# A Hymba-style decoder step on eight cores: squares and scaling moved from GpSimd to ScalarE and VectorE, warm products regrouped

## The chip, the cores and the metric

The kernel runs on all eight cores of one Trainium2 chip, one launch. Each core owns 128 of the 1024 prompt positions and one of the eight sample sequences (4 tokens), and the cores do not talk to each other. The metric is the device time in microseconds of the slowest core, so the slowest of eight spans counts. A core has TensorE (PE), VectorE (DVE), ScalarE (ACT), GpSimd (POOL) and SyncE (SP, which here only issues DMAs).

## The reference, cut to what matters

```python
# n1 = RMSNorm(x); z = n1 @ W_in -> window attention (q, k, v) and retention (qr, kr, vr, gate)
h = x + W_out[ window_attention ; gated-GroupNorm(retention) ]
mn = rms_norm(mem, g_mem); mk, mv = mn @ w_xk, mn @ w_xv       # memory keys and values
h = h + CrossAttn(RMSNorm(h), mk, mv)                          # 4 heads over 256 memory tokens
h = h + W_down relu(RMSNorm(h) W_up)^2
y = RMSNorm_final(h)

def rms_norm(x, g):
    xf = x.astype(F32)
    y = xf * lax.rsqrt(jnp.mean(xf * xf, axis=-1, keepdims=True) + RMS_EPS)
    return (y * g.astype(F32)).astype(x.dtype)
```

Everything is float32. D is 1024, the hidden width of the last part 4096. Every RMSNorm needs the sum of the squares of its input over the 1024 features.

## The kernel before, in words

Activations lie transposed: features on the 128 partitions, in 8 blocks (KB), tokens along the free axis, T = 132 tokens per core. The weights come in chunks of 1024 x 256 (1 MB each), named in CHUNKS: kv, q0, q1, qr, v0, v1, g0, g1 of W_in, mk0 to mk3 and mv0 to mv3 for the memory, out0 to out3, xq0 to xq3, xo0 to xo3, up0 to up15, dn0_0 to dn3_3. They are loaded by SP into a small ring of homes; the next load of a home waits for the VectorE instruction that last read it.

Float32 products are made of two parts. ScalarE writes the high part of a chunk (`hi(name)`, line 501, whi, float32r, 128x2048 elements), VectorE the rest (`lo(name)`, line 1189, wlo, bfloat16). TensorE multiplies whi with the high and low part of the activations (L744, 16 matmuls of 264 columns) and wlo with a bfloat16 copy (L754, 16 matmuls). VectorE then sums the two halves of the bank pair (`summed`, L1212) and scales by the root of the norm (`by_root`, L1217).

Each engine's order is written out by hand. No scheduler moves anything; an instruction that waits holds all behind it on its engine. Semaphores with counted values tie the engines. Products take turns on two pairs of PSUM banks: `begin(name)` on TensorE waits until the result two places earlier in the order of units has been read (`banks_read`). So the product v0 waits for wt0, which ScalarE reads in `win_pT(0)`, and the product qr waits for ws1, which VectorE reads in `win_bias(1)` (L1279).

In the first third, TensorE alternates between the core's own projections and the retention state of all earlier tokens: `before_keys(n)` (L820) projects 128 earlier tokens to keys, VectorE weights them (pri_kw, L1271), and `before_sum(n)` (L828) adds keys times tokens, for n = 0 to 6. Its order here is: own_keys (L811), before_keys 0 and 1, before_sum 0 and 1, kv, its norm sum, before_keys 2, q0, before_sum 2, win_scores 0, before_keys 3, q1, before_sum 3, win_scores 1 (L839), before_keys 4, qr, before_sum 4, win_turn 0, before_keys 5, v0, before_sum 5, the memory's norm sum "nm", and on to g1, the memory's keys and values with the retention between them, then out, xq, cross attention, xo, up, dn.

VectorE's order around the change: `scaled("q1")`, `win_probs(0)` (L1293, L1295, L1298), two copies to qm, `win_bias(1)` (L1279, L1282 and small ones), `before_keys(4)` (L1261, L1263, L1271), `lo("v0")`, `scaled("qr")`, `win_probs(1)`, `lo("v1")`. ScalarE's: `win_exp(0)`, row squares of block 5, `hi("v0")`, `win_exp(1)` (L568, L570), `hi("v1")`, `hi("g0")`, row squares of block 6 (L532), `win_pT(0)`.

The memory (256 tokens, mem, 128x2048) is loaded by SP. GpSimd squares it (L464), scales it by g_mem (L466) and folds the squares of eight blocks into four (L467); TensorE sums the four with a matrix of ones (L778). GpSimd then issues small stores of kv. mem_sq shares the place of sq.

The residual h is kept in hT. In each of the stages xq (n = 0) and up (n = 1) VectorE adds four pairs of blocks into it (`added`, L1433, L1436), ScalarE writes a scaled high part and a bfloat16 copy of each pair (`residual_pieces`), VectorE the low part (`residual_lo`, L1443), and GpSimd squares each pair and adds the squares of the second and third pair into the first (`squared`, L454, L457), so that TensorE sums only four blocks (`residual_norm`, L778 with ADDED). It does so between two products (`first_two`). The third set (n = 2, the last norm) works alike, with the last square on ScalarE (L716), and GpSimd's L494 scales y.

At the very start TensorE waits for data. To bring its clock up it multiplies a tile of zeros, `still`: WARM products of 256 columns (`keep_busy`, L795), and some more inside own_keys ahead of blocks 2 and 4, while the four quarters of krg (loaded by SP, scaled by VectorE, L1246) and two halves of x come in.

Of the kernel before, what the change touches and what calls it, by code (L numbers as in the profile page):

```python
# [49 lines left out]
N_RAW, N_SPLIT = 4, 3  # L50
WARM = 28

# [131 lines left out]
def layer(nc, io):  # L184
    with ExitStack() as ctx:
# [262 lines left out]
        def _(pool):  # L448
            st = Steps(pool, S("pool_steps"))

            def squared(n, j):

                h, q = hT[:, 2 * j:2 * j + 2, :], sq[:, 2 * j:2 * j + 2, 0:T]
                pool.tensor_tensor(q, h, h, ALU.mult).then_inc(S("h_squared"), 1)  # L454
                if j in (1, 2):
                    pool.wait_ge(S("h_squared"), 6 * n + 2 * j)
                    pool.tensor_tensor(sq[:, 0:2, 0:T], sq[:, 0:2, 0:T], q, ALU.add).then_inc(S("h_squared"), 1)  # L457

            pool.memset(qm[:], 0.0).then_inc(S("qm_zeroed"), 1)

            pool.wait_ge(S("par_loaded"), 16)
            pool.wait_ge(S("mem_loaded"), 16)
            pool.wait_ge(S("norm_summed"), 1)
            pool.tensor_tensor(mem_sq, mem[:], mem[:], ALU.mult).then_inc(S("mem_squared"), 1)  # L464
            pool.wait_ge(S("mem_squared"), 1)
            pool.tensor_tensor(mem[:], mem[:], gain(G_MEM, 0, KB, NM), ALU.mult).then_inc(S("mem_gained"), 1)  # L466
            pool.tensor_tensor(mem_sq[:, 0:4], mem_sq[:, 0:4], mem_sq[:, 4:8], ALU.add).then_inc(S("mem_squared"), 1)  # L467

# [9 lines left out]
            pool.dma_start(io["mem_k"], mkT[:, :, 0:OWN_MEM]).then_inc(S("mem_stored"), 16)  # L478
            for j in range(4):
                pool.wait_ge(S("residual"), 2 * j + 2)  # L480
                squared(0, j)
            pool.wait_ge(S("unit_evacuated"), EV["mv3"])
            pool.dma_start(io["mem_v"], mv[0:OWN_MEM, 0, :]).then_inc(S("mem_stored"), 16)
            for j in range(4):
                pool.wait_ge(S("residual"), 8 + 2 * j + 2)
                pool.wait_ge(S("norm_summed"), 5)
                squared(1, j)
            for j in range(4):
                pool.wait_ge(S("residual"), 16 + 2 * j + 2)
                if j < 3:  # L490
                    pool.wait_ge(S("norm_summed"), 6)
                    squared(2, j)
                k = slice(2 * j, 2 * j + 2)
                pool.tensor_tensor(y[:, k, :], hT[:, k, :], gain(G_FIN, 2 * j, 2, T), ALU.mult).then_inc(S("y_gained"), 1)  # L494

        @block.scalar
        def _(act):
# [83 lines left out]
            before_rows(5)  # L581
            hi("v0")
            win_exp(1)
            hi("v1")
# [55 lines left out]
            def residual_pieces(j, n, g):  # L640

                act.wait_ge(S("residual"), 8 * n + 2 * j + 2)
                for out in (a_hl[:, :, 0, :], a_bf):
                    for k in (2 * j, 2 * j + 1):
                        ins = copy(out[:, k, :], hT[:, k, :], par[:, g * KB + k:g * KB + k + 1])
                    ins.then_inc(S("x_hi"), 1)

            residual_pieces(0, 0, G_X)
# [71 lines left out]
        def _(pe):  # L720
# [79 lines left out]
            def own_keys():  # L800

                b = bank_pair("kr")
                for k in range(KB):
                    if k in (2, 4):
                        keep_busy({2: 16, 4: 6}[k])
                    if k % 2 == 0:
# [250 lines left out]
            def residual_norm(n):  # L1057

                pe.wait_ge(S("h_squared"), 6 * n)
                pe.wait_ge(S("states_made"), 4)  # L1060
                norm_sum(sq, T, ADDED)

# [101 lines left out]
            for m in range(4):  # L1164
                for g in range(4):
# [10 lines left out]
                    mm.then_inc(S("unit_done"), 1)  # L1176
            pe.wait_ge(S("h_squared"), 17)
            norm_sum(sq, T, ADDED, last=lambda: pe.wait_ge(S("last_squared"), 1))

        @block.vector  # L1180
        def _(dve):
# [154 lines left out]
            before_keys(4)  # L1336
            lo("v0")
            scaled("qr", zr[:, 0:2, :], rstd0[:, 0:T])
            win_probs(1)
# [311 lines left out]
```

## Time and profile before

| | us |
|---|---|
| median of 3 runs | 345.93 (344.09 to 364.89) |
| the profiled execution | 345.14 |
| its span on the slowest core (core 2) | 343.4 |
| spans of the eight cores | 337.4 to 343.4 |
| mean granted clock of the eight cores | 0.982 to 0.995 |

Busy shares of the span on core 2: TensorE 94%, VectorE 64%, ScalarE 46%, GpSimd 9%. Of the chain of work that ended last 67% are TensorE and 25% VectorE. HBM is read at 227 GB/s over the span, 76.69 MB.

A row of a timeline gives the start and the duration in us, engine, line, operation, output and inputs, and in square brackets the idle time of the engine just before it and what ended it. A row of the windows gives the stretch, its length, the busy time of PE, PEld (weight loads), DVE, ACT and POOL with the number of instructions, the granted clock, the busy share of the DMA engines and GB/s; the third window row was asked for PE alone. The granted clock is the share of TensorE's full clock of 2.4 GHz; 0.5 is the lower level, 1.2 GHz. The row of core 2 in the profile's list stands for the whole time, as the slowest core sets it.

### The profile page before, as it was taken

To read this page: it belongs to the slowest core of one execution; us is meant where nothing else is said; L and a number is where in the kernel's file an instruction comes from. 1 tells how busy PE (TensorE), PEld (TensorE's weight loads), DVE (VectorE), ACT (ScalarE), POOL (GpSimd) and SP (SyncE) were. 2 spreads that over 40 slices of the span, in tenths; PEclk is the share of its full clock that TensorE was granted. 3 is DMA by queue.
4 is the path that set the end of the run, shared out by engine and by line. 5 is a ranking of instruction groups with operands and counts; after the bars stand their busy time and mean duration, and the time that the engine had idled before them with its cause. 6 is when DMAs were issued, how large, how long until landed. Compare 5 with 4: busy or idle time off the path is not lost.

```text
span 343.4 us, 6405 instructions; the slowest of 8 cores (337.4 to 343.4 us)
## 1 busy us (share of the span) xinstructions
PE 321.5 (94%) x2748; PEld 297.5 (87%) x2748; DVE 219.0 (64%) x299; ACT 158.7 (46%) x231; POOL 30.2 (9%) x36
## 2 busy tenths in 40 slices
PE   7899999599999999999988999987899999999991
PEld 6789988499789899989978799987899999999991
DVE  1545979983689743589999995789999810010104
ACT  1347645082534623553769354878899620000001
POOL 0000006600000000002240000310000000120200
PEclk9999999879999999999999999999999999999997
DMA  6999999960333695313987739999999998883001
GB/s 97 339 290 324 345 388 284 314 224 2 122 124 122 180 318 181 141 42 84 288 287 240 253 122 280 318 324 342 340 334 335 336 351 293 312 257 123 0 2 63
DMA packets 13788, 78.30 MB, mean 228 GB/s; under 512 B 1784, under 2 KB 2304, under 8 KB 5824
## 3 DMA queue, kind: packets, MB, share of 16 engines
q1 hardware_dynamic: 13312, 77.21, 69.2%
q0 software_dynamic: 304, 0.66, 0.6%
q8 instruction: 22, 0.36, 0.4%
q10 hardware_dynamic: 144, 0.03, 0.1%
q14 instruction: 6, 0.05, 0.0%
HBM read 76.69 MB, written 1.33 MB: 227 GB/s over the span
## 4 chain that ended last, share of the span: by engine, by line
PE 67%; DVE 25%; issue 3%; DMA 3%; ACT 1%; SPq 0%; DVEq 0%
PE ps L1174 17%; PE ps L744 15%; DVE wlo L1189 9%; PE ps L754 7%; PE ps L820 6%; PE ps L828 6%; DMA krg<-w_in 3%; PE ps L945 3%; PE ps L946 2%; PE ps L949 2%; DVE a_hl L1443 2%; PE ps L778 1%; PE ps L1115 1%; PE ps L930 1%; DVE small L1293 1%
## 5 line engine op out<-in xcount | busy, mean ns | idle before, releaser
L1189 DVE TENSOR_TENSOR wlo<-raw,whi 128x2048 bf16<-128x2048 f32 x44 | 100.5, 2287 | 6.4 <-ACT whi L501 6.1
L501 ACT ACTIVATE whi<-raw 128x2048 fp32r<-128x2048 f32 (+1 forms) x45 | 84.0, 1871 | 32.6 <-PE ps L754 12.9
L744 PE MATMUL ps<-a_hl,whi 128*128 128x264 f32 x448 | 64.5, 296 | 7.1 <-DVE sc L1279 3.9
L744 PEld LDWEIGHTS ps<-a_hl,whi 128*128 128x128 f32 x448 | 58.2, 193 | 8.8 <-issue 8.4
L1174 PE MATMUL ps<-hid,raw 128*128 128x132 f32 x512 | 57.8, 276 | 0.0
L1174 PEld LDWEIGHTS ps<-hid,raw 128*128 128x128 f32 x512 | 57.7, 190 | 0.0
L1538 DVE TENSOR_TENSOR tmp<-ps,rstd 128x264 f32<-128x264 f32 x4 | 1.7, 432 | 54.2 <-PE ps L1174 54.2
L754 PE MATMUL ps<-a_bf,wlo 128*128 128x132 bf16 x448 | 32.3, 224 | 1.9 <-DVE wlo L1189 1.9
L754 PEld LDWEIGHTS ps<-a_bf,wlo 128*128 128x128 bf16 x448 | 27.0, 99 | 3.9 <-issue 2.3
L716 ACT ACTIVATE sq<-x 128x264 f32<-128x264 f32 x1 | 0.4, 422 | 56.9 <-DVE x L1540 56.9
L820 PE MATMUL ps<-krg,pri_xt 128*128 128x256 f32 x112 | 25.7, 382 | 0.1
L828 PE MATMUL ps<-pri_kw,pri_x 128*128 128x256 f32 x112 | 25.5, 382 | 0.0
L820 PEld LDWEIGHTS ps<-krg,pri_xt 128*128 128x128 f32 x112 | 20.8, 190 | 3.9 <-issue 0.7
L828 PEld LDWEIGHTS ps<-pri_kw,pri_x 128*128 128x128 f32 x112 | 21.0, 192 | 2.6
L454 POOL TENSOR_TENSOR sq<-x 128x264 f32<-128x264 f32 x11 | 9.1, 827 | 123.3 <-DVE x L1540 90.3
L744 PE MATMUL ps<-b_hl,whi 128*128 128x264 f32 x128 | 17.7, 289 | 0.7 <-DVE x L1436 0.6
L744 PEld LDWEIGHTS ps<-b_hl,whi 128*128 128x128 f32 x128 | 16.1, 188 | 1.0 <-issue 1.0
L945 PE MATMUL ps<-mhi,whi 128*128 128x256 f32 x64 | 16.4, 294 | 0.0
L960 PE MATMUL ps<-whi,mhi 128*128 128x256 f32 x64 | 16.2, 293 | 0.0
L946 PE MATMUL ps<-mlo,whi 128*128 128x256 f32 x64 | 15.5, 281 | 0.0
L961 PE MATMUL ps<-whi,mlo 128*128 128x256 f32 x64 | 15.3, 279 | 0.0
L1531 DVE TENSOR_REDUCE tmp<-ps 128x264 f32<-128x528 f32 x16 | 11.1, 702 | 3.2 <-PE ps L754 3.2
(237 smaller groups left out, 428.9 us busy)
## 6 DMA issues: line engine op xcount, KB each, us to landing
raw<-w_up SPq DMA_DIRECT2D x16, 1024.0 KB, 11.3
raw<-w_dn SPq DMA_DIRECT2D x16, 1024.0 KB, 9.6
raw<-w_in SPq DMA_DIRECT2D x7, 1024.0 KB, 10.1
raw<-w_mk SPq DMA_DIRECT2D x4, 1024.0 KB, 10.7
raw<-w_mv SPq DMA_DIRECT2D x4, 1024.0 KB, 6.2
raw<-w_out SPq DMA_DIRECT2D x4, 1024.0 KB, 6.1
raw<-w_xq SPq DMA_DIRECT2D x4, 1024.0 KB, 8.4
raw<-w_xo SPq DMA_DIRECT2D x4, 1024.0 KB, 6.2
```

The costliest lines, as they stand in the source:

```text
L501: return act.activation(out, in_, ACT.Copy, scale=scale)
L744: pe.matmul(ps[:, b + m, 0:w], whi[:, s, k, m * P:(m + 1) * P], hl[:, k0 + k].rearrange("p a t -> p (a t)"), start=first and k == 0, stop= ...
L754: mm = pe.matmul(ps[:, b + m, 0:w], wlo[:, s, k, m * P:(m + 1) * P], bf[:, k0 + k, :], start=False, stop=last and k == KB - 1, skip_group_ ...
L820: mm = pe.matmul(ps[:, bank_pair(f"pk{n}"), 0:RH * RQ], pri_xt[n % 3][:, k, :], krg[:, k, :], start=k == 0, stop=k == KB - 1)
L828: mm = pe.matmul(ps[:, 4 + f // 2, f % 2 * 2 * P:(f % 2 + 1) * 2 * P], pri_x[n % 4][:, f * P:(f + 1) * P], pri_kw[n % 2][:], start=n == 0 ...
L945: pe.matmul(ps[:, b, 0:NM], w, mhi[:, k, :], start=k == 0, stop=False)
L946: pe.matmul(ps[:, b, 0:NM], w, mlo[:, k, :], start=False, stop=False)
L960: pe.matmul(ps[:, b, 0:CW], mhi[:, k, c], whi[:, s, k, :], start=k == 0, stop=False)
L961: pe.matmul(ps[:, b, 0:CW], mlo[:, k, c], whi[:, s, k, :], start=False, stop=False)
L1174: mm = pe.matmul(ps[:, b + i, 0:T], w[:, k, i * P:(i + 1) * P], hid[:, g * KB + k, :], start=g == 0 and k == 0, stop=g == 3 and k == KB - ...
L1189: dve.tensor_tensor(wlo[:, w % N_SPLIT], raw_of(c), whi[:, w % N_SPLIT].bitcast(F32), ALU.subtract).then_inc(S("w_lo"), 1)
L1531: dve.tensor_reduce(tmp[:, b], halves(pair(name, 2 * T)), AX.X, ALU.add).then_inc(S("up_summed"), 1)
```

## The change

The squares and the scaling of the memory go from GpSimd to ScalarE, where they stand between `hi("v0")` and `win_exp(1)`: one Square over all of it and eight copies with a scale per partition. The folding of its squares goes to VectorE, behind `lo("v0")`. The squares of the residual in the stages xq and up go to ScalarE, behind the pieces of each pair; nothing folds them any more, and TensorE sums eight blocks. The last norm is as before but for its counts. GpSimd keeps its stores, the last squares and L494. WARM goes from 28 to 46, the products inside own_keys from 16 and 6 to 4 and 4.

```diff
-WARM = 28
+WARM = 46
@@ gpsimd
-            def squared(n, j):
+            def last_squared(j):
                 h, q = hT[:, 2 * j:2 * j + 2, :], sq[:, 2 * j:2 * j + 2, 0:T]
                 pool.tensor_tensor(q, h, h, ALU.mult).then_inc(S("h_squared"), 1)
                 if j in (1, 2):
-                    pool.wait_ge(S("h_squared"), 6 * n + 2 * j)
+                    pool.wait_ge(S("h_squared"), 8 + 2 * j)
                     pool.tensor_tensor(sq[:, 0:2, 0:T], sq[:, 0:2, 0:T], q, ALU.add).then_inc(S("h_squared"), 1)
             pool.memset(qm[:], 0.0).then_inc(S("qm_zeroed"), 1)
-            pool.wait_ge(S("par_loaded"), 16)
-            pool.wait_ge(S("mem_loaded"), 16)
-            pool.wait_ge(S("norm_summed"), 1)
-            pool.tensor_tensor(mem_sq, mem[:], mem[:], ALU.mult).then_inc(S("mem_squared"), 1)
-            pool.wait_ge(S("mem_squared"), 1)
-            pool.tensor_tensor(mem[:], mem[:], gain(G_MEM, 0, KB, NM), ALU.mult).then_inc(S("mem_gained"), 1)
-            pool.tensor_tensor(mem_sq[:, 0:4], mem_sq[:, 0:4], mem_sq[:, 4:8], ALU.add).then_inc(S("mem_squared"), 1)
...
-            for j in range(4):
-                pool.wait_ge(S("residual"), 2 * j + 2)
-                squared(0, j)
             pool.wait_ge(S("unit_evacuated"), EV["mv3"])
             pool.dma_start(io["mem_v"], mv[0:OWN_MEM, 0, :]).then_inc(S("mem_stored"), 16)
             for j in range(4):
-                pool.wait_ge(S("residual"), 8 + 2 * j + 2)
-                pool.wait_ge(S("norm_summed"), 5)
-                squared(1, j)
-            for j in range(4):
                 pool.wait_ge(S("residual"), 16 + 2 * j + 2)
+                if j == 0:
+                    pool.wait_ge(S("par_loaded"), 16)
                 if j < 3:
                     pool.wait_ge(S("norm_summed"), 6)
-                    squared(2, j)
+                    last_squared(j)
@@ scalar
             hi("v0")
+            act.wait_ge(S("mem_loaded"), 16)
+            act.wait_ge(S("norm_summed"), 1)
+            act.activation(mem_sq, mem[:], ACT.Square).then_inc(S("mem_squared"), 1)
+            act.wait_ge(S("mem_squared"), 1)
+            for k in range(KB):
+                ins = copy(mem[:, k, :], mem[:, k, :], par[:, G_MEM * KB + k:G_MEM * KB + k + 1])
+            ins.then_inc(S("mem_gained"), 1)
             win_exp(1)
@@ scalar, residual_pieces(j, n, g)
                     ins.then_inc(S("x_hi"), 1)
+                if n == 1:
+                    act.wait_ge(S("norm_summed"), 5)
+                act.activation(sq[:, 2 * j:2 * j + 2, 0:T], hT[:, 2 * j:2 * j + 2, :], ACT.Square).then_inc(S("h_squared"), 1)
@@ tensor, own_keys
-                        keep_busy({2: 16, 4: 6}[k])
+                        keep_busy(4)
@@ tensor, residual_norm(n)
-                pe.wait_ge(S("h_squared"), 6 * n)
+                pe.wait_ge(S("h_squared"), 4 * n)
                 pe.wait_ge(S("states_made"), 4)
-                norm_sum(sq, T, ADDED)
+                norm_sum(sq, T, range(KB))
@@ tensor, end
-            pe.wait_ge(S("h_squared"), 17)
+            pe.wait_ge(S("h_squared"), 13)
@@ vector
             lo("v0")
+            dve.wait_ge(S("mem_squared"), 1)
+            dve.tensor_tensor(mem_sq[:, 0:4], mem_sq[:, 0:4], mem_sq[:, 4:8], ALU.add).then_inc(S("mem_squared"), 1)
             scaled("qr", zr[:, 0:2, :], rstd0[:, 0:T])
```

## Rows read from the trace of the kernel before

**Rows 1.** The list of cores: span and mean granted TensorE clock.
```profile
core 2: 343.4 us, clock 0.983
core 3: 341.9 us, clock 0.982
...
core 7: 338.2 us, clock 0.995
```

**Rows 2.** Core 2: a product in TensorE's timeline, and three windows.
```profile
66.77 3.86 PE L744 MATMUL ps<-a_hl,whi 128*128 128x264 f32 x16 [3.85 <-DVE sc L1279]
...
65.00:70.00 5.00, 3.23 (x15) 3.27 (x16) 4.79 (x13) 1.63 (x8) 0.55 (x2) 0.55 1.04 340
70.00:75.00 5.00, 5.00 (x32) 4.58 (x32) 3.77 (x9) 4.84 (x6) 0.00 (x0) 0.76 0.87 287
...
110.00:165.00 55.00, 55.00 (x462) 1.00 0.53 172
```

**Rows 3.** Core 2: timeline of GpSimd and VectorE, 54 to 74 us.
```profile
54.09 3.60 POOL L464 TENSOR_TENSOR sq<-mem 128x2048 f32<-128x2048 f32 x1 [53.23 <-DMA mem<-mem_t]
55.05 2.93 DVE L1217 TENSOR_TENSOR zq<-zq,rstd 128x264 f32<-128x264 f32 x1
57.77 3.67 POOL L466 TENSOR_TENSOR mem<-mem,par 128x2048 f32<-128x2048 f32 x1
57.91 3.56 DVE L1293 TENSOR_TENSOR small<-small 128x4 f32<-128x4 f32 x1
...
73.54 0.15 DVE L1293 TENSOR_TENSOR small<-small 128x4 f32<-128x4 f32 x1
```

**Rows 4.** Core 2: ScalarE's timeline, the beginning of win_exp(1).
```profile
68.37 0.21 ACT L568 ACTIVATE small<-small 128x4 f32<-128x4 f32 x1 [12.34 <-DVE small L1287]
```

**Rows 5.** Core 2: groups by line and shape (count, busy us, mean ns, idle before).
```profile
L501 ACT ACTIVATE whi<-raw 128x2048 fp32r<-128x2048 f32 x43 | 82.0, 1909 | 32.6 <-PE ps L754 12.9 <-PE ps L949 9.1 <-PE ps L964 8.0
L708 ACT ACTIVATE hid<-tmp 128x264 f32<-128x264 f32 x16 | 6.8, 424 | 0.5
...
L1312 DVE TENSOR_TENSOR sq<-sq 128x1040 f32<-128x1040 f32 x1 | 1.2, 1237 | 0.0
```

**Rows 6.** Core 7: timelines of GpSimd, TensorE and ScalarE, 58 to 75 us.
```profile
58.88 3.60 POOL L464 TENSOR_TENSOR sq<-mem 128x2048 f32<-128x2048 f32 x1 [58.01 <-DMA mem<-mem_t]
...
67.01 3.72 PE L828 MATMUL ps<-pri_kw,pri_x 128*128 128x256 f32 x16 [0.94 <-DVE pri_kw L1271]
...
70.81 1.91 ACT L501 ACTIVATE whi<-raw 128x2048 fp32r<-128x2048 f32 x1 [0.63 <-DMA raw<-w_in]
...
73.67 1.06 ACT L501 ACTIVATE pT<-ps 128x512 f32<-128x512 f32 x2
...
74.88 2.18 PE L744 MATMUL ps<-a_hl,whi 128*128 128x264 f32 x16
```

**Rows 7.** Core 2: timeline of the first residual stage.
```profile
174.34 2.46 DVE L1443 SCALAR_TENSOR_TENSOR a_hl<-x,par,a_hl 128x132 fp32r<-128x132 f32 x4
...
180.65 0.62 DVE L1443 SCALAR_TENSOR_TENSOR a_hl<-x,par,a_hl 128x132 fp32r<-128x132 f32 x2 [0.84 <-ACT a_hl L501]
...
181.49 1.06 PE L778 MATMUL ps<-sq,tab 128*128 128x132 f32 x8
...
183.39 0.70 DVE L1212 TENSOR_REDUCE xq<-ps 128x264 f32<-128x528 f32 x1
```

**Rows 8.** Core 2: timeline of the second residual stage.
```profile
221.99 2.26 DVE L1443 SCALAR_TENSOR_TENSOR a_hl<-x,par,a_hl 128x132 fp32r<-128x132 f32 x4
...
233.90 2.17 PE L744 MATMUL ps<-a_hl,whi 128*128 128x264 f32 x16 [1.65 <-DVE tmp L1531]
```

**Rows 9.** TensorE's timeline of the start: two rows of core 2, one of core 3.
```profile
1.06 4.69 PE L795 MATMUL ps<-still 128*128 128x256 bf16 x28 [1.06 <-DVE still L1237]
...
10.70 1.17 PE L811 MATMUL ps<-x,krg 128*128 128x132 f32 x8 [1.13 <-DVE krg L1246]
...
9.65 2.10 PE L811 MATMUL ps<-x,krg 128*128 128x132 f32 x8 [3.23 <-DMA x<-x_own]
```

## The prediction

> **What bounds the kernel now.** I read the list of cores first, then TensorE's timeline and the windows on the slowest core, then what VectorE, GpSimd and ScalarE did in the stretch where TensorE stood still, then the same stretch on another core. In the list of cores the reader is to see that the time is that of one of eight: core 2 ends at 343.4 us, core 3 at 341.9, core 7 at 338.2 [rows 1]. The execution took 345.14 us, so 1.74 us lie around the span of core 2. The three runs shown have a median of 345.93 us (0.2% above this execution); I sum against 345.14.
>
> TensorE is the path almost everywhere: in 110 to 165 us it is busy for all 55 us at full clock. The exception is on core 2 at 66.77 us: the product qr (L744) begins after 3.85 us of idleness that a VectorE instruction of line L1279 ended, and its 16 matmuls then take 3.86 us [rows 2], where the 16 of v0 on core 7 take 2.18 [rows 6]. The windows say why: the granted clock is 0.55 in 65 to 70 us and 0.76 in 70 to 75, that is a mixture of 1.2 and 2.4 GHz [rows 2]. The lost time is about 3.23 x 0.45 + 5.00 x 0.24 = 2.65 us; since the 0.55 also averages over idle time I take 2.5. So this place costs core 2 about 3.85 + 2.5 = 6.35 us. Without it core 2 would end at 337.0.
>
> Why was VectorE late? GpSimd squares the memory from 54.09 to 57.69 us and scales it from 57.77 to 61.44. VectorE's L1217 began at 55.05 and ended at 57.98, just behind the first; its L1293, four numbers per partition, began at 57.91 and ended at 61.47, just behind the second. The same L1293 takes 0.15 us at 73.54 [rows 3]. VectorE stood still for as long as GpSimd's instruction ran. These instructions stand ahead of L1279, which TensorE awaited. The Trainium skill, SBUF — State Buffer (Who interferes with whom), gives the rule behind it: a VectorE instruction with two SBUF inputs and a GpSimd instruction that reads SBUF exclude each other for the whole instruction. By that rule, the trace agrees.
>
> **The change, part by part.** (1) Memory squares and scaling leave GpSimd. ScalarE gets one Square of 128x2048 and eight copies of 128x256 with a scale, between hi("v0") and win_exp(1). A copy of 128x2048 takes 1.91 us, a Square of 128x264 0.42 [rows 5], so the upper price is 1.9 + 8 x 0.42 = 5.3 us, the lower 2 x 1.9 = 3.8 (the scaling as dear as one large copy); I take 5.2, the shape of the second row being nearly that of the copies. It is hidden: at this very place ScalarE waited 12.34 us for VectorE, until 68.37 [rows 4]. Its start at 56 us leaves it done by about 61.2 even though it also waits for the memory load, which had landed when GpSimd started at 54.09 [rows 3]. On core 7 GpSimd started at 58.88 [rows 6], so ScalarE would be done there at about 64.1 and win_exp(1) at about 66.2, hi("v1") at 68.1: still ahead of g0's landing, below. If that cover were gone, the 5.2 us would delay win_exp(1), hi("v1"), hi("g0") and win_pT(0), which are queued behind it on ScalarE, and bank release for v0 on TensorE. VectorE gets the addition, 128x1024, behind lo("v0"): 1.24 us by L1312 [rows 5], beside TensorE's qr and key products. It is less than what VectorE lost to the two GpSimd instructions above: 3.56 - 0.15 on L1293, and 2.93 less at most 0.62 on L1217 (0.62 is what two VectorE instructions of 128x132 take [rows 7], its 264 elements together), so at least 5.7 us come back to VectorE.
>
> The skill also speaks against this part: Perfetto Trace Analysis (Optimizing Scalar/DVE Operations) warns that moving work between GpSimd and VectorE might not help. By that rule the addition brings nothing; by the rows it is hidden, and the sum is the same.
>
> (2) What comes next at that place. Removing a stall is worth only what the next late thing allows, so I looked at core 7, which has the same wait at L828 but with 0.94 us and no fall of the clock [rows 6]. TensorE would want the product v0 at 74.88 - 0.94 = 73.94. But v0's banks are free only behind ScalarE's win_pT(0), which is queued behind hi("g0"), and hi("g0") began at 70.81 because the load of g0 landed only then (ScalarE waited 0.63 us for it). hi, the row squares of block 6 and two pT copies end at 73.67 + 1.06 = 74.73. So on core 7 the floor under v0 is 74.73 and the gain is 0.15 of the 0.94: it ends at 338.05. This floor is a load in SP's queue that the change does not move; GpSimd's small stores behind the memory work leave earlier, but ahead of g0's landing both times. On core 2 the floor is lower than its need: the memory had landed 4.8 us earlier than on core 7 (54.09 against 58.88 [rows 3, 6]), g0 therefore, as an estimate, near 66 and v0 possible from 70; wanted it is at 77 less 6.35 or later. It keeps its 6.35.
>
> (3) Residual squares. GpSimd did four squares and two additions in each of two stages; ScalarE now does four squares, 0.42 us each at most (L708) [rows 5], and TensorE sums eight blocks in place of four. Four blocks took 1.06 us with their tail (L778, eight records) [rows 7], so TensorE has some 0.98 us more in each stage. VectorE gains: L1443 four times took 2.46 us beside GpSimd, twice 0.62 without it [rows 7], so 1.22 us are given back; but ScalarE's extra square delays the operand by some 0.5 us, and I keep 0.7. In the first stage VectorE's L1212 started at 183.39 [rows 7], as TensorE had just finished the sum and product before it: gaining 0.7 on VectorE and losing 0.98 on TensorE plus a wait for the fourth square makes it +0.3 us (bounds -0.7 and +1.0). In the second stage TensorE stands 1.65 us before the product at 233.90, waiting for VectorE [rows 8], which hides the 0.98; L1443 took 2.26 in place of 1.24 there, of which 0.6 goes to ScalarE's delay: -0.4 us (bounds -1.0 and +0.3). Together -0.1.
>
> (4) Warm products: 28 became 46, the two groups in own_keys 16 and 6 became 4 and 4. The 28 took 4.69 us on core 2 [rows 9], so 18 more cost at most 18 x 0.17 = 3.0 us, at full clock about 2. They end near 7.7 in place of 5.75, and 12 fewer follow in the next group. On core 2 the third and fourth blocks begin at 10.70 for want of krg, which is the DMA [rows 9]; the path is unchanged: 0 (bounds 0 and +1.0). Core 3 is the one that gains: it stood 3.23 us until x landed at 9.65, and its eight matmuls then took 2.10 us, where core 2's took 1.17 [rows 9]: half the clock. With the longer start it would stand about 1.3 us, keep the clock and come in level with the others, bounded like core 7 by g0: about 338.
>
> **Sum.** Core 2: 343.4 - 6.35 = 337.0. Core 7: 338.05. Core 3: about 338. The slowest of eight then has 338.05 - 0.1 = 337.95; with 1.74 around it, 339.7 us. The time falls by less than the stall of the slowest core, because another core takes its place.
>
> **The rivals.** A, the forecast: the load of g0 holds the slowest core; 338.7 to 340.8 us. B, the load lands earlier or the floor is softer: core 7 keeps its 0.94 (337.3), core 2 at 337.0, residual stages at their better bounds (-0.8): 336.5 + 1.74 = 338.2 us, 337.4 to 338.7. For it: core 2's memory load came 4.8 us earlier than core 7's. Against: it must hold on all eight cores. C, the clock falls at the start of some core: core 2 now stands 1.13 us before 10.70, and will stand about 1.6 us, as the groups of warm products between are shorter. Eight matmuls at half clock cost 0.93 more [rows 9]; with the 24 others and the key products behind them 2 to 3 us: 342.2 us. Against: core 7 stood 0.94 and core 2 1.13 with no fall. The skill, TensorE: Matmul & The Clock Gate (What's actually happening), says that the slow state is the default and activity releases it; by that rule the thinner groups speak for C. D, the change does not do what it says: VectorE is late at L1279 for another reason, such as its own queue, and the stall returns: 345 us, within 1 us. Against: both held instructions end with GpSimd's. E, slower than before: the square of the fourth residual piece stands on ScalarE ahead of norm_sum and of hi("xq2"), so TensorE's wait in front of the cross scores grows. Its place is 181 to 189 us and again 229 to 234; its price is that of core 2 now, 3.85 + 2.5 us a stage. It decides when the wait grows from about 1 us to about 3.85 in both: 339.7 + 12.7 = 352.4. Four squares are 1.7 us, so the chance is small.
>
> **How the numbers follow.** A 0.52, B 0.25, C 0.11, D 0.07, E 0.04, 0.01 for the rest. The likeliest is A with 339.7. The range takes in A, most of B and C's centre: 337.6 to 342.3. 2% is about what a measurement of this kernel can tell from no change; off the median of 345.93 that is 339.0. Below it lie B and a share of A (0.08): 0.33 faster. Slower by over 2% is E: 0.04. The rest, 0.63, is within 2%.
>
> **What would show it.** Right: no GpSimd arithmetic ahead of the last stage; L1217 and L1293 in 55 to 62 us at under 0.62 and at 0.15; no wait of TensorE at L744 or L828 near 60 to 70 us, clock 1.00 there on all cores; ScalarE waiting for the load of g0 and then v0 starting right behind pT on the slowest core; L1443 twice in 0.6 everywhere; L778 with 16 records and about 2 us in each residual stage; core 3 without half clock. Wrong: spans of all cores under 337 (B), a clock under 1.00 before 15 us (C), a stall still ending with L1279 or L1271 (D), TensorE waits over 3 us behind L778 (E). What would make the forecast wrong most easily is the floor: whether ScalarE's order behind hi("g0") or the load sets v0.

## The result, and the profile after

The changed kernel takes 339.9 us (median of five executions, 339.57 to 387.32) where the kernel before, run beside it, takes 345.51 (five, 344.09 to 364.89). The ratio of the executions at full clock is 0.9866, 95% interval 0.9838 to 0.9894: within 2%, and faster by 1.3%. 339.7 was forecast. The profiled execution took 342.23 us, 1.8 of them around the slowest core's 340.4. In some executions, of the experiments above all, some or all cores ran at a lower granted clock, whatever the kernel; only executions and cores at full clock (mean over 0.98) are compared below, and an experiment without such an execution has no time.

The list of cores of the changed kernel (span, mean granted clock):

```profile
core 0: 340.4 us, clock 0.988
...
core 2: 335.4 us, clock 0.992
core 3: 335.7 us, clock 0.995
...
core 5: 338.0 us, clock 0.993
```

Core 2 has lost 8.0 us and core 3 6.2 [rows 1]. Seven cores end at 338.0 or earlier; the time is now core 0's. VectorE on core 2, in the stretch of [rows 3] (timeline: start, duration, instruction, idle time before it):

```profile
53.96 0.43 DVE L1214 TENSOR_TENSOR zq<-zq,rstd 128x264 f32<-128x264 f32 x1
54.31 0.15 DVE L1290 TENSOR_TENSOR small<-small 128x4 f32<-128x4 f32 x1
...
64.15 1.22 DVE L1336 TENSOR_TENSOR sq<-sq 128x1024 f32<-128x1024 f32 x1
```

What took 2.93 and 3.56 us takes 0.43 and 0.15. The qr product waits on no core, and the granted clock between 60 and 70 us is 1.00 on all eight. TensorE on core 0 (timeline, then two windows; columns: stretch, its length, PE busy with its records, granted clock, DMA share, GB/s):

```profile
76.19 3.61 PE L741 MATMUL ps<-a_hl,whi 128*128 128x264 f32 x16 [2.62 <-ACT pT L488]
```
```profile
70.00:75.00 5.00, 3.57 (x18) 1.00 1.00 352
75.00:80.00 5.00, 3.81 (x22) 0.66 0.46 193
```

And what ScalarE did on core 0:

```profile
59.02 1.91 ACT L572 ACTIVATE sq<-mem 128x2048 f32<-128x2048 f32 x1 [1.83 <-DMA mem<-mem_t]
60.96 3.31 ACT L488 ACTIVATE mem<-mem,par 128x256 f32<-128x256 f32 x8
...
72.13 1.91 ACT L488 ACTIVATE whi<-raw 128x2048 fp32r<-128x2048 f32 x1 [3.99 <-DMA raw<-w_in]
...
74.98 1.06 ACT L488 ACTIVATE pT<-ps 128x512 f32<-128x512 f32 x2
```

This is the chain that the prediction put under v0: load of g0, its rounding, the row squares, the pT copies, v0. ScalarE waited for g0's load on every core, 1.23 to 3.99 us. TensorE then waited for pT on five: 2.62 us (core 0), 1.43 (core 5), 0.60 (core 6), 0.45 (core 7), 0.28 (core 2). On core 0 the clock fell after it, to 0.66 in 75 to 80 us, a mixture of its two levels, and v0's 16 matmuls took 3.61 us instead of some 2.2. The memory work costs ScalarE 1.91 + 3.31 = 5.22 us, and they are hidden: behind them ScalarE still waits for g0's load.

For the rest I split each core's span at the start of the kv product (the first matmuls of the hi product with a_hl, at 27 to 32 us): what lies ahead of it is the start, what lies behind it holds the memory work and the residual stages.

| kernel | kv product starts, us: median of 8 cores (range) | from there to the end, us, each core at full clock |
|---|---|---|
| before | 28.5 (27.5 to 32.3) | 309.3, 309.4, 309.5, 309.6, 312.6, 313.2, 313.5, 314.8 |
| after | 27.6 (26.8 to 28.6) | 307.3, 307.4, 307.8, 308.0, 308.0, 308.8, 309.9, 311.8 |
| warm products only | 27.5 (26.9 to 29.4) | 309.4, 309.6, 309.7, 309.9, 315.5, 315.6 |
| memory work only | 28.5 (27.6 to 30.2) | 307.7, 307.8, 307.8, 307.8, 309.0, 309.5, 309.5, 309.9 |
| residual stages only | 29.5 (28.1 to 30.3) | 309.1, 309.4, 314.9, 315.2 |
| after, pT copies first | 27.8 (26.8 to 29.2) | 307.3, 307.3, 307.3, 307.4, 307.7, 308.0, 308.3, 308.6 |
| before, GpSimd's work late | 28.2 (27.2 to 31.3) | 311.8, 313.3, 314.7, 315.5 |
| after, idle GpSimd products | 27.5 (26.5 to 28.3) | 308.7, 308.9, 309.9, 310.2 |
| after, idle GpSimd memsets | 27.5 (26.7 to 28.3) | 307.3, 307.8, 308.1, 308.7 |
| after, half the residual sum | 28.1 (26.4 to 28.3) | 306.4, 307.3, 308.2, 308.9 |

Before, the eight cores form two groups, around 309.5 and 312.6 to 314.8; afterwards there is one, around 307.9, with the two cores that wait longest for pT above it.

Which group a core falls in goes with when its memory lands, as GpSimd starts then. Three kernels keep GpSimd's work where it was (before, warm products only, residual stages only), and on all their 24 cores TensorE waits for VectorE. Where GpSimd began 25.6 to 27.8 us behind the kv product (five cores), TensorE waited 3.85 to 5.28 us ahead of qr; at 28.2 to 29.8 us (eight cores) it waited 1.96 to 2.70 us ahead of `before_sum(4)` (L828 in the kernel before); from 29.9 us on (eleven cores) 0.91 to 1.55 us at that same place, with one exception of 2.47 (core 0 of the kernel before). So the cores without a stall of several microseconds paid as well. On core 7 of the kernel before, the 128x4 instruction that stood beside GpSimd's second one is this, where the changed kernel has 0.15 us:

```profile
62.61 3.57 DVE L1287 TENSOR_TENSOR small<-small 128x4 f32<-128x4 f32 x1
```

### The profile page after: what moved, and what is told of

The parts are those of the page before. It is cut to its first block, busy times and chain, and to the rows that moved or that the text cites. A ratio compares the mean times of both kernels' runs of the same rounds, so it can differ in the third digit from the quotient of the medians.

```text
span 340.4 us, 6444 instructions; the slowest of 8 cores (334.1 to 340.4 us)
## 1 busy us (share of the span) xinstructions
PE 322.8 (95%) x2768; PEld 298.9 (88%) x2768; DVE 209.7 (62%) x300; ACT 166.3 (49%) x248; POOL 10.5 (3%) x21
## 4 chain that ended last, share of the span: by engine, by line
PE 63%; DVE 20%; DMA 8%; ACT 3%; issue 3%; SPq 2%; DVEq 0%; ACTq 0%
PE ps L1171 17%; PE ps L741 13%; DVE wlo L1186 9%; PE ps L751 6%; PE ps L817 5%; PE ps L825 5%; DMA raw<-w_in 5%; DMA krg<-w_in 3%; PE ps L942 3%; PE ps L943 2%; PE ps L946 2%; PE ps L775 2%; PE ps L1112 1%; PE ps L927 1%; DVE rdev L1197 1%
## 5 line engine op out<-in xcount | busy, mean ns | idle before, releaser
L751 PE MATMUL ps<-a_bf,wlo 128*128 128x132 bf16 x448 | 31.4, 221 | 0.9 <-DVE wlo L1186 0.9
L751 PEld LDWEIGHTS ps<-a_bf,wlo 128*128 128x128 bf16 x448 | 26.2, 97 | 2.7 <-issue 1.2
L957 PE MATMUL ps<-whi,mhi 128*128 128x256 f32 x64 | 16.2, 292 | 0.0
L957 PEld LDWEIGHTS ps<-whi,mhi 128*128 128x128 f32 x64 | 12.0, 188 | 0.8 <-issue 0.8
```

The costliest lines, as they stand in the source:

```text
L751: mm = pe.matmul(ps[:, b + m, 0:w], wlo[:, s, k, m * P:(m + 1) * P], bf[:, k0 + k, :], start=False, stop=last and k == KB - 1, skip_group_ ...
L957: pe.matmul(ps[:, b, 0:CW], mhi[:, k, c], whi[:, s, k, :], start=k == 0, stop=False)
```

## The experiments

### One part of the change at a time

The kernel before with the memory work alone moved:

```diff
-            pool.tensor_tensor(mem_sq, mem[:], mem[:], ALU.mult)...
-            pool.tensor_tensor(mem[:], mem[:], gain(...), ALU.mult)...
-            pool.tensor_tensor(mem_sq[:, 0:4], mem_sq[:, 0:4], mem_sq[:, 4:8], ALU.add)...
...
+            act.activation(mem_sq, mem[:], ACT.Square)...        # behind hi("v0")
+            for k in range(KB): ins = copy(mem[:, k, :], mem[:, k, :], par[...])
+            dve.tensor_tensor(mem_sq[:, 0:4], mem_sq[:, 0:4], mem_sq[:, 4:8], ALU.add)...  # behind lo("v0")
```

> The kernel before with only the memory work moved: squares and scaling to ScalarE, the halves' sum to VectorE. My theory expects most of the whole change's gain: the wait ahead of the qr product gone on every core and the clock at 1.00 between 60 and 70 us, 340.6 us (339.3 to 342.3) instead of 345.5. What is then left is either the late start of one core (about 342) or the product v0 waiting for ScalarE's copy of the turned window weights on a core where the weights g0 land late (about 340). The rival, that the stall came from VectorE's own queue and stays, expects 344 to 346. A second rival, that ScalarE becomes late by its 5.2 us more, expects a new wait of PE for ScalarE behind v0 and 342 to 345.

342.17 us (three executions, 342.04 to 342.17), ratio 0.9898, interval 0.9853 to 0.9944. It is at the upper end of what I expected, and carries 1.0% of the whole change's 1.3% (the two intervals overlap). The wait ahead of qr is gone on all cores. The slowest core is 2, at 340.2 us. Its timeline of TensorE, with the window of its start:

```profile
8.85 1.26 PE L812 MATMUL ps<-x,krg 128*128 128x132 f32 x8 [2.01 <-DMA x<-x_own]
9.90 3.50 PE L796 MATMUL ps<-still 128*128 128x256 bf16 x16
...
30.23 2.30 PE L745 MATMUL ps<-a_hl,whi 128*128 128x264 f32 x16
...
76.63 2.19 PE L745 MATMUL ps<-a_hl,whi 128*128 128x264 f32 x16 [1.00 <-ACT pT L495]
```
```profile
10.00:15.00 5.00, 5.00 (x33) 0.69 1.05 358
```

Two things hold it: x landed late, the clock fell to 0.69 in 10 to 15 us, and the kv product began at 30.23 instead of the median of 28.5; and v0 waited 1.00 us for pT. The first of these is what the warm products are there to change.

The start alone (28 warm products become 46; the groups of 16 and 6 become 4 and 4):

> The kernel before with only the start changed: 46 warm products instead of 28, and 4 and 4 instead of 16 and 6 between the key products. My theory (the gain of the whole change comes from the stall ahead of the qr product, which GpSimd's memory work causes in VectorE's queue, and not from the start) expects 345.3 us (343.8 to 346.5): on the slowest core the qr product still waits some 3 to 4 us and runs at a low clock, and only a core that is late at the start (core 3 before) gains. The rival, that the gain is one of the start (products better spread, clock higher), expects 340 to 341.5 us, as the whole change gives.

344.16 us in one execution, beside 344.85 to 346.26 in four of the kernel before: within what I expected. The stall is there at full size, so the start is not what removes it (core 0):

```profile
8.96 1.14 PE L811 MATMUL ps<-x,krg 128*128 128x132 f32 x8 [0.18 <-DMA x<-x_own]
...
10.38 1.10 PE L811 MATMUL ps<-x,krg 128*128 128x132 f32 x8
...
66.42 3.86 PE L744 MATMUL ps<-a_hl,whi 128*128 128x264 f32 x16 [5.28 <-DVE sc L1279]
```

But the start is worth more than I said. On core 0 the kernel before had this:

```profile
8.66 1.14 PE L811 MATMUL ps<-x,krg 128*128 128x132 f32 x8 [2.71 <-DMA x<-x_own]
...
11.39 1.07 PE L811 MATMUL ps<-x,krg 128*128 128x132 f32 x8
```

From the first key product to the second it is 11.39 - 8.66 = 2.73 us with 16 warm products between, and 10.38 - 8.96 = 1.42 with four: 1.3 us on the path wherever krg is there already. And the clock stays up: between 10 and 20 us it was below 1.00 on 8 of 32 cores with the old groups (before, memory work only, residual stages only, GpSimd's work late), and on none of 48 with the new ones (the six other kernels of the table). The eight cores whose clock fell had stood 1.83 to 3.23 us ahead of their first key product; with the new groups no core stood there for more than 1.24 us. Over the same cores the kv product begins at a median of 28.5 us (27.2 to 32.3) and of 27.6 (26.4 to 29.4).

The residual stages alone (squares on ScalarE, eight blocks summed):

> The kernel before with only the residual stages changed: the squares on ScalarE behind the pieces, all eight blocks summed by TensorE. My theory expects about nothing: +0.3 us in the first stage and -0.5 in the second, 345.4 us (344.4 to 346.4), with PE's wait for the up product's pieces shorter and its norm sums eight instead of four products. The rival that the residual stages carry a gain of the change of their own expects 343 or less; the one that the eight-block sum is paid for in full in both stages expects 346.5 or more.

344.90 us (five executions, 342.92 to 346.64), ratio 0.9985, interval 0.9934 to 1.0037: no difference, as expected. Behind the kv product its cores take 309.1 to 309.4 or, with the stall (5.22 us ahead of qr on core 1, 5.26 on core 7), 314.9 to 315.2, as before.

### Is it GpSimd's work that stops VectorE?

The kernel before, with GpSimd's three instructions only held back:

```diff
             pool.wait_ge(S("norm_summed"), 1)
+            pool.wait_ge(S("unit_done"), MM["qr"])
             pool.tensor_tensor(mem_sq, mem[:], mem[:], ALU.mult)...
```

> The kernel before with GpSimd's three memory instructions held back until TensorE has done the product qr. Same engines, same instructions, only later. My theory expects VectorE's chain at 55 to 62 us at full speed (0.43 and 0.15 us, where 2.93 and 3.56 were), the wait ahead of qr gone and the clock at 1.00 between 60 and 70 us, as with the work moved to other engines; some 3.6 us of VectorE are lost later instead, between 70 and 84 us, where they can hold up v1's or g0's operand. 341 to 345 us, less than before. The rival that the wait ahead of qr is not GpSimd's work expects the wait of 3 to 5 us still there and 344 to 347.

It has no time; four cores of the profiled execution can be compared. Core 2, GpSimd and VectorE in the timeline:

```profile
65.70 3.60 POOL L465 TENSOR_TENSOR sq<-mem 128x2048 f32<-128x2048 f32 x1 [64.83 <-PE ps L755]
69.37 3.67 POOL L467 TENSOR_TENSOR mem<-mem,par 128x2048 f32<-128x2048 f32 x1
73.01 2.37 POOL L468 TENSOR_TENSOR sq<-sq 128x1024 f32<-128x1024 f32 x1
```
```profile
54.77 0.43 DVE L1218 TENSOR_TENSOR zq<-zq,rstd 128x264 f32<-128x264 f32 x1
55.12 0.15 DVE L1294 TENSOR_TENSOR small<-small 128x4 f32<-128x4 f32 x1
...
66.30 3.28 DVE L1218 TENSOR_TENSOR zr<-zr,rstd 128x264 f32<-128x264 f32 x1
69.51 3.56 DVE L1294 TENSOR_TENSOR small<-small 128x4 f32<-128x4 f32 x1
...
73.31 3.21 DVE L1299 TENSOR_SCALAR sc<-sc,small 128x256 f32<-128x256 f32 x4
```

The stretched instructions have moved with GpSimd's. The wait ahead of qr is gone, and another has come, with the same fall of the clock (0.66 in 80 to 85 us):

```profile
79.56 5.41 PE L829 MATMUL ps<-pri_kw,pri_x 128*128 128x256 f32 x16 [2.66 <-DVE pri_kw L1272]
```

So the stall follows the time of GpSimd's work, and moving that later heals nothing: 311.8 to 315.5 us behind the kv product, where the kernel before had 309.3 to 314.8. VectorE's chain at full speed and the lost wait ahead of qr came as expected; the new loss, which I had counted as smaller than the one removed, is not.

Next, the changed kernel with arithmetic on GpSimd that nothing depends on, on a buffer free at the time, once products that read two operands, once memsets that read none:

```diff
...
+            pool.wait_ge(S("mem_loaded"), 16)
...
+            for _ in range(12):      # or range(24) with memset(spare, 0.0)
+                st.did(pool.tensor_tensor(spare, spare, spare, ALU.mult))
+                st.settle()
...
+            act.wait_ge(S("pool_steps"), 13)      # or 24; on ScalarE, much later
```

> The changed kernel with idle arithmetic put back on GpSimd, on a buffer that nobody uses then: behind the memory load one memset and twelve products of two SBUF operands, 128x512 each, about 0.9 us apiece (a quarter of the 3.6 us that 128x2048 took before), some 11 to 13 us in all. No result hangs on it. My theory (VectorE's instructions stand still while GpSimd's arithmetic runs, whatever the data) expects VectorE's 128x4 and 128x264 instructions between 55 and 70 us to grow from 0.15 and 0.43 us to 0.8 to 1.3 us where they meet one, TensorE waiting again for VectorE ahead of qr or of the products of the keys by 1 to 5 us on most cores, and 341 to 346 us. The rival, that VectorE was late before because of the data it shared or of its own queue, expects VectorE's durations and the time as in the changed kernel, 339 to 340.5.

> As the kernel with idle products on GpSimd, but with 24 memsets of 128x512 instead, which read nothing: 24 x 0.4 = about 10 us. If reading SBUF is what makes GpSimd hold VectorE up, VectorE's durations stay as in the changed kernel (0.15 us for 128x4, 0.43 for 128x264) and so does the time, 339 to 340.5 us: that is what I expect. If any GpSimd instruction on SBUF does it, VectorE's instructions grow by up to 0.4 us each where they meet, with 340.5 to 344.

On core 2 the twelve products lay between 58.9 and 75.1 us, ten of them of 1.04 to 1.11 us; the 24 memsets of 0.53 us lay between 56.2 and 70.2. ScalarE's added wait is no matter, as that instruction comes behind 100 us. VectorE on core 2 with the products, then with the memsets:

```profile
61.39 0.82 DVE L1291 TENSOR_TENSOR small<-small 128x4 f32<-128x4 f32 x1
...
62.32 1.01 DVE L1294 TENSOR_TENSOR small<-small 128x4 f32<-128x4 f32 x1
...
66.50 2.06 DVE L1346 TENSOR_TENSOR sq<-sq 128x1024 f32<-128x1024 f32 x1
68.48 0.69 DVE L1219 TENSOR_REDUCE zr<-ps 128x264 f32<-128x528 f32 x1
...
70.91 4.35 DVE L1305 TENSOR_SCALAR sc<-sc,small 128x256 f32<-128x256 f32 x4
```
```profile
64.18 1.22 DVE L1344 TENSOR_TENSOR sq<-sq 128x1024 f32<-128x1024 f32 x1
...
66.05 0.43 DVE L1222 TENSOR_TENSOR zr<-zr,rstd 128x264 f32<-128x264 f32 x1
66.40 0.15 DVE L1298 TENSOR_TENSOR small<-small 128x4 f32<-128x4 f32 x1
...
66.81 2.39 DVE L1303 TENSOR_SCALAR sc<-sc,small 128x256 f32<-128x256 f32 x4
```

Beside the products, four-number instructions with two operands grow from 0.16 and 0.15 us to 0.82 and 1.01 and the addition from 1.22 to 2.06, while a reduction of PSUM stays at 0.69. Beside the memsets the two-operand ones stay at 1.22, 0.43 and 0.15. The four scalings of 128x256 (1.14 us in the changed kernel) grow in both, to 4.35 and to 2.39. So it is GpSimd's reading that stops VectorE's two-operand instructions, while the scalings are held up even by writes alone; my expectation that the memsets would change no duration missed this second form. The Trainium skill, SBUF — State Buffer (Who interferes with whom), tells both cases apart in this way: two SBUF inputs contend with a GpSimd instruction that reads, and the modes of tensor_scalar that use both ports contend with any. The trace agrees.

The holding goes both ways. The longest of the twelve products, and what VectorE did beside it:

```profile
64.51 2.97 POOL L467 TENSOR_TENSOR prev_bf<-prev_bf 128x512 f32<-128x512 f32 x1
64.03 2.55 DVE L1196 TENSOR_TENSOR wlo<-raw,whi 128x2048 bf16<-128x2048 f32 x1
```

The price is another matter. With the products the four cores at full clock take 308.7 to 310.2 us behind the kv product, 0.8 to 2.3 more than the changed kernel's 307.9, and on cores 0 and 2 part of that is v0 waiting for pT again (1.70 and 1.01 us). I had expected TensorE to wait 1 to 5 us for VectorE on most cores; the longest such waits were 0.56, 0.37 and 1.12 us (cores 1, 3 and 2). With the memsets it is 307.3 to 308.7, about nothing. That the products started at a kinder time does not explain it: on cores 1 and 3 they began 27.7 and 27.4 us behind the kv product, where GpSimd's two instructions of 3.6 us cost a wait of 5.22 us on two cores (27.6 and 27.7), and they ran for 16.2 us in all against 9.7. Short GpSimd instructions let VectorE in between; two of 3.6 us in a row, ahead of the numbers that TensorE waits for, do not.

### The floor under v0

Two edits of the changed kernel work on it from either side. In the first ScalarE copies pT before it waits for g0:

```diff
             hi("v1")
+            win_pT(0)
             hi("g0")
             before_rows(6)
-            win_pT(0)
```

> The changed kernel with ScalarE's order turned: the copy of the turned window weights before the rounding of g0 and the row squares of block 6, instead of behind them. My theory (the slowest core of the changed kernel is set by the landing of g0, through ScalarE's queue, in front of v0) expects the wait of v0 for ScalarE gone on all cores (2.62 us on core 0 of the changed kernel, 1.43 on core 5), and with it the low clock there; 337.3 us (336.0 to 338.7). The rival that v0's wait is only seen there and would fall on the next product (g0's own rounding, then a microsecond later) expects 339.5 to 340.5, with PE waiting for ScalarE or VectorE ahead of g0.

338.82 us in one execution, 0.1 above the range that I expected; the changed kernel had 339.57 to 339.9 in three and 342.23 in the one above. TensorE waits for ScalarE by over 0.4 us on no core between 62 and 100 us. Core 0, ScalarE and then TensorE:

```profile
68.53 1.08 ACT L488 ACTIVATE pT<-ps 128x512 f32<-128x512 f32 x2 [2.92 <-PE ps L720]
69.50 1.91 ACT L488 ACTIVATE whi<-raw 128x2048 fp32r<-128x2048 f32 x1
```
```profile
72.04 2.31 PE L741 MATMUL ps<-a_hl,whi 128*128 128x264 f32 x16
```

Behind the kv product no core takes more than 308.6 us, where cores 0 and 5 took 311.8 and 309.9. The gain is smaller than I expected (1.1 us off the median, not 2.6), since the slowest cores are now those whose kv product starts late: core 6, 29.0 + 308.0 = 337.0, and core 4, 29.2 + 307.7 = 336.9.

The second edit leaves ScalarE's order and issues g0's load ahead of five small transfers:

```diff
             chunk("v1")
+            chunk("g0")
             sp.dma_start(kcT[:], io["cache_kt"])...
             ... (vc, sst, two cache stores)
-            chunk("g0")
```

> The changed kernel with g0's load issued ahead of the five small transfers that stood before it (two caches, the state, two cache stores); ScalarE's order as in the changed kernel. My theory (v0 waits for ScalarE because ScalarE first waits for g0's load) expects g0 to land 0.5 to 1.5 us earlier, ScalarE's wait for it and TensorE's wait ahead of v0 to shrink by as much (2.6, 1.4 and 0.6 us on three cores of the changed kernel), and 339.1 us (338.2 to 340.0). The rival that the load is set by the transfers ahead of it and by all cores sharing the memory expects g0 to land as late as before and 339.5 to 340.3.

It has no time. The trace answers the question of the wait on the four cores whose clock was 1.00 until v0 (ScalarE on core 0):

```profile
65.66 3.94 ACT L488 ACTIVATE whi<-raw 128x2048 fp32r<-128x2048 f32 x2
```

v1 and g0 are rounded back to back, so g0 had landed by 65.66 + 3.94 - 1.91 = 67.7; in the changed kernel it was 72.13. By the same reckoning it came at least 4.4, 1.7, 3.5 and 1.6 us earlier on cores 0 to 3, where I had expected 0.5 to 1.5; on core 0 the load was issued some 3.5 us earlier (52.3 instead of 55.80). ScalarE waits for g0 on none of these four cores, and TensorE does not wait ahead of v0.

The copy first once more, and both edits together, twice:

> The kernel with ScalarE's copy of the turned weights first, once more, for a time with an interval: 338.8 us as in its one undisturbed execution (338.0 to 339.4), no wait of TensorE for ScalarE over 0.4 us between 62 and 100 us, and 307.3 to 308.6 us from the kv product to the end on every undisturbed core, so that what is left between the cores is when the kv product starts (26.8 to 29.2 us).

> Both edits together: the copy of the turned weights first and g0's load ahead of the small transfers. With ScalarE's queue no longer in front of v0, an earlier g0 should bring nothing: 338.8 us (338.0 to 339.4), within 0.3 of the kernel with the copy alone. The rival that g0's own operand is the next thing TensorE waits for expects another 0.5 to 1 us less.

> Both edits together once more, for a time at full clock: the runs of the last session had a granted clock of 0.93 to 0.96 on all cores, before and after alike. On an undisturbed chip I expect 338.6 us (337.8 to 339.4) against 345.5 of the kernel before, 307.3 to 308.6 us from the kv product to the end on every core, and no wait of TensorE for ScalarE ahead of v0. If an earlier g0 shortened what follows v0 as well, it would be 338 or less and 307 or less from the kv product on.

None of the three has a time, so which version is best stays open. TensorE waits for ScalarE ahead of v0 on no core of the three. Some cores kept a granted clock of 1.00 up to 110 us, and up to there the stretch can be compared: from the start of the kv product to the first product of the memory keys.

| kernel | us, cores at clock 1.00 from 30 to 110 us (after: core 0 too, at 0.98) |
|---|---|
| after (the last two are cores 5 and 0) | 78.2, 78.2, 78.6, 78.7, 78.8, 79.7, 80.7, 82.7 |
| copy first (both runs) | 78.1, 78.1, 78.2, 78.2, 78.2, 78.3, 78.4, 78.6, 79.1, 79.4 |
| g0 early | 78.2, 78.6 |
| both (both runs) | 78.2, 78.2, 78.2, 78.2, 78.4, 78.9 |

All versions share the same least value, 78.1 to 78.2 us, and the copy first cuts the changed kernel's tail of 79.7 to 82.7; two cores are too few to show that for the earlier g0 alone. Up to this point an earlier g0 brings nothing of its own beyond the one wait; what it does behind it no run shows. The 79.1 and 79.4 that are left have another reason: on these two cores TensorE waited 0.76 and 1.02 us for VectorE ahead of `before_sum(3)`. Such a wait comes and goes between cores and versions, also where GpSimd does nothing.

### The price of the eight-block sum

The changed kernel, with TensorE summing blocks 0 to 3 only, which leaves out half of the sum:

```diff
-                norm_sum(sq, T, range(KB))
+                norm_sum(sq, T, range(KB // 2))
```

> The changed kernel with TensorE summing only blocks 0 to 3 of the residual's squares in the first two norms, that is the old number of products; half of each sum is left out. It prices the eight-block sum. The predicted price was 0.98 us in each stage, of which the first stage bears most and the second none. From the kv product to the end the changed kernel takes 307.3 to 308.6 us on cores that don't wait for ScalarE ahead of v0; my theory expects 0.5 to 1.2 us less here, with 0.8 to 1.0 of it in the first stage. The rival that the sum is hidden in both stages (VectorE is what TensorE waits for next) expects 0 to 0.3 less, the waits behind it longer by as much.

TensorE in the two stages, core 1 of the changed kernel and core 0 of this one:

```profile
167.58 1.72 PE L741 MATMUL ps<-a_hl,whi 128*128 128x264 f32 x12
...
180.27 2.22 PE L1089 MATMUL ps<-mkT,xq 128*128 128x256 f32 x8 [0.91 <-DVE xq L1214]
...
215.49 1.72 PE L741 MATMUL ps<-a_hl,whi 128*128 128x264 f32 x12
...
224.96 2.17 PE L741 MATMUL ps<-a_hl,whi 128*128 128x264 f32 x16 [0.63 <-DVE tmp L1530]
```
```profile
168.00 1.72 PE L741 MATMUL ps<-a_hl,whi 128*128 128x264 f32 x12
...
179.78 2.22 PE L1089 MATMUL ps<-mkT,xq 128*128 128x256 f32 x8 [0.88 <-DVE xq L1214]
...
215.02 1.71 PE L741 MATMUL ps<-a_hl,whi 128*128 128x264 f32 x12
...
224.45 2.18 PE L741 MATMUL ps<-a_hl,whi 128*128 128x264 f32 x16 [1.54 <-DVE tmp L1530]
```

First stage, from the first product to the cross scores: 180.27 - 167.58 = 12.69 us against 179.78 - 168.00 = 11.78, so the sum costs 0.91. Second, to the second up product: 9.47 against 9.43; here it is hidden, and the wait for VectorE grows from 0.63 to 1.54 in its stead. In the kernel before the first distance was 12.24 (core 1, 182.65 - 170.41), in the kernel with the memory work alone moved 12.24 and the second 9.96. Over these distances the residual part of the change costs 12.69 - 12.24 = 0.45 us and gains 9.96 - 9.47 = 0.49. But it also gains ahead of the first one. TensorE's wait for VectorE in front of the last out product, core 1 with the memory work alone moved and with the whole change:

```profile
165.59 2.17 PE L745 MATMUL ps<-b_hl,whi 128*128 128x264 f32 x16 [0.62 <-DVE x L1439]
164.66 2.17 PE L741 MATMUL ps<-b_hl,whi 128*128 128x264 f32 x16 [0.26 <-DVE x L1435]
```

That is 0.35 us, so the first stage costs 0.1 and the two together gain 0.4: 307.8 us behind the kv product on core 1, and 307.4.

## Why the forecast came true, and where it did not

**The stall: right.** VectorE was held up by GpSimd's memory work; with that gone, qr waits on no core and the clock stays at 1.00. Three runs carry it: the start alone leaves the stall (5.28 us), the memory work alone removes it, and the same work held back takes the stretched instructions and a stall along. On core 2 the stretch from the kv product to the memory keys fell from 85.2 to 78.7 us, 6.5 for the 6.35 forecast.

**Other cores: the term was undersized.** I gave core 7 0.15 us of its 0.94, under a floor read off one execution (g0's landing at 70.81 us). The wait and the floor were both off. `before_sum(4)` began on core 7 67.01 - 28.74 = 38.27 us behind the kv product. Now it is this row, 64.08 - 27.37 = 36.71 behind it:

```profile
64.08 3.67 PE L825 MATMUL ps<-pri_kw,pri_x 128*128 128x256 f32 x16
```

Of the 1.56 us 0.4 were lost ahead of GpSimd's work (the wait ahead of `before_sum(3)`, which comes and goes), so that work had cost 1.15. The floor took back 0.6 of it: g0's landing moves, and ScalarE began with g0 at 68.47 us on core 7 and at 72.13 on core 0. With 0.4 from the residual stages core 7 gained 309.4 - 308.0 = 1.4 us behind the kv product, and the group of cores without a stall went from 309.5 to about 307.9. With the memory work alone moved, cores 1, 3 and 5 of that group took 307.8, core 7, which waited 0.42 us ahead of `before_sum(3)` and 0.28 for pT, 309.0.

**The floor: right in kind, wrong in core and size.** The slowest core was set by g0's load through ScalarE's order; but it was core 0, and its wait of 2.62 us brought a fall of the clock (3.61 us for v0 instead of 2.2) that I had not put on this floor. It touched core 2 as well (0.28 us), where I had put g0's landing near 66 us and ScalarE began with it at 68.36. Turning ScalarE's order removed it on all cores; the earlier load did on the four that can be compared.

**The start: wrong.** "The path is unchanged: 0" was read from core 2, which waited for krg. Where krg was there, 12 fewer warm products in the first group took 1.3 us off the path, and the clock no longer fell on any of 48 cores. The median core gained 0.9 us, core 3 4.5 (kv product at 32.3, then 27.8; I had said it would be level with the others). Rival C, a fall of the clock at the start, went the other way: it was the old groups that had it, on 8 of 32. What I had left out is that the longer start shortens the wait ahead of the first key product, from up to 3.23 us to 1.24 at most.

**Residual stages: right in kind, a little small.** +0.1 and -0.5 measured, +0.3 and -0.4 forecast: VectorE's relief ahead of the first stage was not counted. The sum was priced at 0.98 and costs 0.91 in the first stage, nothing in the second. Rival E did not come: TensorE's wait ahead of the cross scores was 0.91 us, 0.97 before.

**The sum.** That 339.7 came so close is partly luck: it rests on errors that nearly cancel. On the gain's side 0.9 us of the start and 1.6 us of the cores without a stall were missing; a core with neither a late start nor a late g0 ends at 334 to 336 us, not at 337. On the other side I had not seen that either lateness can strike any core: eight cores draw for the worst. The floor took core 0 to 340.4 in the profiled execution; in the three others at full clock the slowest core ended at 337.8 to 338.1, beside the 337.95 of the sum, and which of the two held it there they do not show. Without the floor the kernel takes 338.8 (one execution), between rival B's 338.2 and the forecast.

## What to carry to other kernels

When a small VectorE instruction takes microseconds, look at what GpSimd runs beside it: it is not slow, it is held up, and the remedy is to take the reading work off GpSimd or to cut it small, not to run it later. Price a warm-up on several cores: filler that is hidden on the core whose load is late lies on the path of the one whose load is there. And a queue in order behind a late load holds up everything put behind it; what does not need the load goes in front of it, and a big load goes ahead of small ones.

## What the runs showed of the hardware

- Beside GpSimd instructions that only write (0.53 us each), VectorE's two-operand instructions kept their 0.15, 0.43 and 1.22 us, but four tensor_scalar of 128x256 took 2.39 us instead of 1.14; beside products they took 4.35.
- The holding goes both ways: a GpSimd product of 1.04 us took 2.97 when VectorE's subtraction of 128x2048 had begun 0.5 us before it.
- One 1 MB load moved ahead of five small transfers was issued 3.5 us earlier (core 0) and had landed at least 1.6 to 4.4 us earlier on four cores, each compared with the same core of one other execution.
- The length of a wait alone does not say whether TensorE's clock falls. After 2.62 us ahead of v0 the granted clock was 0.66 over 5 us, after 2.66 (GpSimd's work late, core 2) too, and after 2.12 (before, core 6) the product behind took 5.41 us instead of 3.72; after 2.44 (GpSimd's work late, core 0) and 1.43 (after, core 5) it stayed at 1.00.
